# Sample loads reissued by step, scaling of sample probabilities as a step of its own, and a last layer norm with the residual in PSUM

## The chip, the cores and the metric

The kernel runs on one core of one Trainium2 chip. The metric is the device time of one launch in microseconds (us). The engines are TensorE (PE, with PEld its weight loads), VectorE (DVE), ScalarE (ACT) and GpSimd (POOL). SyncE (SP) computes nothing and issues most transfers; POOL issues some as well. Each engine runs its own instructions in program order and waits on semaphores for the others.

## The reference

One layer of a decoder step for a prompt of 512 tokens and 8 sample sequences of 8 new tokens each with a past of 256 (576 tokens in all, 1024 features, float32). Cut to what the change touches:

```python
z = x @ w_in                                        # columns split among mixers and gates
y_conv, y_dil, y_nsa = conv(z), dilated_attention(z, caches), sparse_attention(z, caches)
mix = (sum(sigmoid(g_b) * (y_b @ P_b) for b in branches)) @ w_out
x = layer_norm(x * ALPHA + mix, ln1_g, ln1_b)
ple = sigmoid(x @ ple_gate) * (p_l @ ple_proj)
ffn = moe_ffn(x)                                    # two of 16 experts per token, weighed
x = layer_norm(x * ALPHA + ffn + ple, ln2_g, ln2_b) # last layer norm
```

## The kernel before, in words

The program is written out by hand, engine by engine. In order of time: projections (to about 370 us), prompt attention in 24 pairs of heads and query tiles (to 526), sample attention (526 to 691), gates and branch products (691 to 860), output product, first layer norm and routing (to 1027), the 16 experts (to 1385), and the last layer norm.

**The sample stage.** The list `SAMPLE_STEPS` (`sample_steps`, line 232) is walked by PE, ACT, DVE and SP alike; each does its own part of every step. Steps are `keys` (PE turns the cached keys of sequence n, half b), `scores` (units 0 to 5: one of dilated attention and two of sparse attention in each half of the sequences), `turn` (PE turns the probabilities), `sums` (probabilities times values), `turn_sums`, and `early`. An early step is a *filler*: half a product of a later stage, eight chunks (16 PE passes, the gate of the convolution branch) or four (8 passes, its branch product), which keeps PE busy. Fillers 0 and 1 run among the last prompt pairs, 2 to 31 in the list. After a filler of 8 passes DVE multiplies gate and product (line 1938).

Before, DVE scales the probabilities of a unit (`scale_probs`, lines 1964 to 1979) at the unit's `turn` step. PE's turn (line 1200) waits for it.

SP loads by the same list. `load_keys(n)` (line 815, six transfers, two buffers) waits until the keys two sequences earlier are turned. `load_nsa_values(n)` (line 824, five transfers) brings the cached and new values of sequence n. `load_early(c)` (line 831) brings the weights of fillers 4c to 4c + 3. Before the list, SP issues keys 0 and 1, then keys 2, values 0 and 1, keys 3, values 2 and 3. The prompt probabilities' buffers, which keys and values overlie, come free pair by pair.

Behind the last sums' turn SP issues the branch weights (lines 890 to 894); PE's first branch product (through line 982) waits for them.

**The end.** Each expert's rows go to `y_d` in DRAM. POOL waits for all stores, reads the count that says whether an expert has more than 128 tokens, branches (line 2428), and gathers each token's two rows back, for five tiles of tokens (the last with 64 rows), by two transfers a tile (line 2421). PE weighs and adds them with diagonal matrices into PSUM (line 1505). DVE adds that to the residual `res` in SBUF (line 2278), takes mean and variance (lines 2056 to 2059), ACT the root; DVE forms the reciprocal and the bias (lines 2284 and 2285), ACT normalises (line 1775), DVE multiplies by the gain (line 2266), and POOL adds the bias (line 2414; DVE does so for the last tile, line 2271). SP stores each tile.

Of the kernel before, what the change touches and what calls it, by code (L numbers as in the profile page):

```python
# [231 lines left out]
def sample_steps():  # L232
# [28 lines left out]
    with_early(("scores", 4, 0))  # L261
    with_early(("turn", 3, 0))
    with_early(("scores", 5, 0))
    with_early(("sums", 3, 0), ("turn", 4, 0))
    with_early(("turn_sums", 3, 0), ("sums", 4, 0), ("turn", 5, 0))
    with_early(("turn_sums", 4, 0), ("sums", 5, 0))
# [62 lines left out]
def bass_hybrid_decoder_step_kernel(nc, A, C, O):  # L329
# [26 lines left out]
    with ctx:  # L356
# [62 lines left out]
        new_nsa_v = [view(o, 256) for o in (14336, 14592, 48640, 35480)]  # L419
# [139 lines left out]
        diag_ready, weighed, added = sem("diag_ready"), sem("weighed"), sem("added")  # L559
        rstd_ready, normalized, gained = sem("rstd_ready"), sem("normalized"), sem("gained")  # L560
# [11 lines left out]
        combined, last_combined, y_out = sem("combined"), sem("last_combined"), sem("y_out")  # L572
# [161 lines left out]
        def _(sp):  # L734
# [230 lines left out]
            for i in range(NT):  # L965
                if i < NT - 1:
                    sp.wait_ge(combined, i + 1)
                else:
                    sp.wait_ge(last_combined, 1)
# [7 lines left out]
        def _(pe):  # L977
# [309 lines left out]
            for step in range(N_PAIRS + 1):  # L1287
                if step < N_PAIRS:
                    pair_scores(step, 4, 6)
                turn_part(step, 0)  # L1290
# [3 lines left out]
                if step == N_PAIRS:  # L1294
                    pe.wait_ge(pair_read, 6 * N_PAIRS)
                    early_product(0)
# [14 lines left out]
            for kind, a, b in SAMPLE_STEPS:  # L1311
# [10 lines left out]
                else:  # L1322
# [156 lines left out]
            with pe.If(most > P):  # L1479
# [3 lines left out]
                with pe.Fori(1, N_BLOCK - N_EXP + 1) as b:  # L1483
# [10 lines left out]
                    down_product(0).then_inc(over["down"], 1)  # L1494


            pe.wait_ge(diag_ready, 1)
            for i in range(NT):
                m = token_rows(i)
                pe.wait_ge(picked_in[i], 32)  # L1500
                if i >= 4:
                    pe.wait_ge(added, i - 3)
                for h in range(2):
                    for j in range(2):
                        mm = nc.tensor.matmul(bank(i, h)[0:m, :], gate_diag[0:m, j, i, 0:m],
                                              picked[i][j][0:m, 512 * h:512 * h + 512], start=(j == 0), stop=(j == 1))
                mm.then_inc(weighed, 1)

# [3 lines left out]
        def _(act):  # L1512
# [258 lines left out]
            for i in range(NT):  # L1771
                root(NT + i)
                act.wait_ge(rstd_ready, i + 1)
                x = res[0:token_rows(i), i, :]
                nc.scalar.activation(x, x, ACT.Identity, bias=lnsd[0:token_rows(i), 3:4], scale=lnsd[0:token_rows(i), 2:3])\
# [5 lines left out]
        def _(dve):  # L1781
# [255 lines left out]
            for kind, a, b in SAMPLE_STEPS:  # L2037
# [4 lines left out]
                elif kind == "turn":  # L2042
# [9 lines left out]
            def row_statistics(i, x):  # L2052

                m = token_rows(i)
                for h in range(2):
                    ins = v.bn_stats(lnst[0:m, 6 * h:6 * h + 6], x[0:m, 512 * h:512 * h + 512])
# [4 lines left out]
            def layer_norm(i, x):  # L2061

                m = token_rows(i)
                row_statistics(i, x)
# [198 lines left out]
            def gain(i):  # L2263
                x = res[0:token_rows(i), i, :]
                dve.wait_ge(normalized, i + 1)
                ins = v.tensor_tensor(x, x, ln[0:token_rows(i), 2, :], ALU.mult)
                if i < NT - 1:
                    ins.then_inc(gained, 1)
                    return
                link(ins)  # L2270
                v.tensor_tensor(x, x, ln[0:token_rows(i), 3, :], ALU.add).then_inc(last_combined, 1)
# [214 lines left out]
```

## Time and profile before

| what | value |
|---|---|
| median of 3 runs | 1441.61 us (1440.65 to 1443.88) |
| profiled execution, own time | 1443.43 us, span 1441.6 us |
| mean granted clock of TensorE | 0.972 of 2.4 GHz |
| PE busy, of the span | 1349.7 us (94%) |
| DVE busy | 356.1 us (25%) |
| ACT, POOL busy | 235.7 us (16%), 118.7 us (8%) |

The profile shows one execution. A row of a timeline gives start, length, engine, line, operation and count, and in square brackets how long the engine had stood idle before and what ended that. The chain of waits is followed back from the last instruction; the time outside PE's part of it is what something else set.

### The profile page before, as it was taken

Reading aid. Unit: us, or ns where it says so; the run is one execution under the profiler, and the core shown is the slowest. Engines: PE = TensorE matmul, PEld = TensorE weight load, DVE = VectorE, ACT = ScalarE, POOL = GpSimd, SP = SyncE. Lnnn points to the kernel's source line nnn. Section 1 sums busy time; section 2 is a strip of 40 time slices with the busy share of each in tenths; the row PEclk is TensorE's granted clock in tenths of the full one; section 3 lists DMA queues with packets and bytes.
Section 4 is the critical chain, followed back from the end, with each engine's and each line's share of the span. In section 5 each row is a group of like instructions: output and inputs, shape, how many; then the busy total and the mean of one; then the engine's idle time right before and its main releaser. Section 6 shows DMA issues by size and latency. Waiting matters only on the chain.

```text
span 1441.6 us, 14900 instructions
## 1 busy us (share of the span) xinstructions
PE 1349.7 (94%) x5847; PEld 842.1 (58%) x5847; DVE 356.1 (25%) x1000; ACT 235.7 (16%) x562; POOL 118.7 (8%) x182
## 2 busy tenths in 40 slices
PE   7999999999899996898999999999999999999963
PEld 4777557777666674575777774454444444444421
DVE  1130003110568731222111113541111111111118
ACT  1001000000477831322000000010000000000002
POOL 1000001010400030300000000003000000000022
PEclk9999999999899997999999999999999999999986
DMA  9963313522220054532902008230599999999442
GB/s 271 104 125 76 117 55 129 137 76 96 84 58 1 2 161 118 155 95 83 260 1 117 1 1 310 91 129 17 179 357 327 346 331 327 349 327 339 160 154 72
DMA packets 127796, 221.18 MB, mean 153 GB/s; under 512 B 19440, under 2 KB 65456, under 8 KB 127573
## 3 DMA queue, kind: packets, MB, share of 16 engines
q1 hardware_dynamic: 112710, 179.78, 37.6%
q0 software_dynamic: 15024, 40.54, 10.8%
q8 instruction: 43, 0.70, 0.2%
q14 instruction: 19, 0.16, 0.0%
HBM read 194.41 MB, written 24.27 MB: 152 GB/s over the span
## 4 chain that ended last, share of the span: by engine, by line
PE 87%; DVE 5%; SPq 2%; DMA 2%; issue 2%; ACT 1%; POOL 0%; POOLq 0%; DVEq 0%; ACTq 0%
PE ps L982 29%; PE ps L1408 15%; PE ps L593 9%; PE ps L1420 8%; PE ps L1282 6%; PE ps L1032 4%; PE ps L1112 3%; PE ps L1147 3%; PE ps L1123 2%; PE ps L1069 1%; PE ps L1402 1%; DMA arena<-c_pick_dram 1%; PE ps L1217 1%; DVE arena L2285 1%; PE ps L1257 1%
## 5 line engine op out<-in xcount | busy, mean ns | idle before, releaser
L982 PE MATMUL ps<-arena 128*128 128x288 f32 x1696 | 415.3, 407 | 0.6 <-DVE arena L1938 0.5
L982 PEld LDWEIGHTS ps<-arena 128*128 128x128 f32 x1696 | 322.4, 191 | 90.2 <-DVE arena L1938 1.0
L1408 PE MATMUL ps<-arena 128*128 128x512 f32 x512 | 226.9, 597 | 1.9 <-DVE arena L2197 1.9
L1408 PEld LDWEIGHTS ps<-arena 128*128 128x128 f32 x512 | 96.7, 192 | 117.9 <-issue 117.9
L593 PE MATMUL ps<-arena 128*128 128x512 f32 (+3 forms) x456 | 152.4, 546 | 1.9 <-DVE arena L2159 1.7
L593 PEld LDWEIGHTS ps<-arena 128*128 128x128 f32 (+1 forms) x456 | 67.4, 173 | 82.6 <-issue 81.3
L1420 PE MATMUL ps<-arena 128*128 128x512 f32 x256 | 112.6, 593 | 0.9 <-DVE arena L2200 0.9
L1282 PE MATMUL ps<-arena 128*128 128x288 f32 x384 | 101.2, 415 | 10.7 <-DMA arena<-w_branch_conv_dram 10.7
L1282 PEld LDWEIGHTS ps<-arena 128*128 128x128 f32 x384 | 72.1, 194 | 32.0 <-DMA arena<-w_branch_conv_dram 11.1
L1420 PEld LDWEIGHTS ps<-arena 128*128 128x128 f32 x256 | 47.5, 190 | 55.2 <-issue 54.0
L1032 PE MATMUL ps<-arena 128*128 128x384 f32 (+1 forms) x192 | 63.9, 494 | 0.0
L1112 PE MATMUL ps<-arena 64*128 64x256 f32 (+4 forms) x288 | 56.2, 447 | 4.2 <-DVE arena L1894 2.6
L1894 DVE CUSTOM_DVE_ANT_0 arena<-ps,arena 128x31 f32<-128x31 f32 (+4 forms) x144 | 52.7, 407 | 11.4 <-PE ps L1123 6.2
L1032 PEld LDWEIGHTS ps<-arena 128*128 128x128 f32 x192 | 36.3, 190 | 26.6 <-issue 10.0
L1583 ACT COPY arena<-ps 128x512 f32<-128x512 f32 (+1 forms) x84 | 42.9, 535 | 36.6 <-PE ps L1123 36.4
L1123 PE MATMUL ps<-arena 128*128 128x128 f32 (+1 forms) x300 | 45.7, 284 | 3.2 <-ACT arena L1583 2.6
L2158 DVE TENSOR_TENSOR arena<-arena,ps 128x576 f32<-128x576 f32 x16 | 12.1, 754 | 148.2 <-PE ps L982 148.2
L1147 PE MATMUL ps<-arena 128*64 128x128 f32 (+1 forms) x600 | 46.0, 284 | 0.8 <-ACT arena L1583 0.8
L1573 ACT ACTIVATE arena<-arena 128x31 f32<-128x31 f32 (+4 forms) x96 | 45.5, 476 | 0.6 <-DVE arena L1894 0.6
L1123 PEld LDWEIGHTS ps<-arena 128*128 128x128 f32 (+1 forms) x300 | 31.3, 138 | 20.4 <-ACT arena L1583 10.9
L1147 PEld LDWEIGHTS ps<-arena 128*64 128x64 f32 (+1 forms) x600 | 31.8, 137 | 15.5 <-issue 10.1
L1112 PEld LDWEIGHTS ps<-arena 64*128 64x128 f32 x288 | 27.8, 193 | 18.3 <-issue 9.5
(243 smaller groups left out, 888.5 us busy)
## 6 DMA issues: line engine op xcount, KB each, us to landing
arena<-expert_w_gate_dram SPq DMA_DIRECT2D x16, 2048.0 KB, 9.5
arena<-expert_w_up_dram SPq DMA_DIRECT2D x16, 2048.0 KB, 8.6
arena<-expert_w_down_dram SPq DMA_DIRECT2D x16, 2048.0 KB, 9.8
arena<-w_in_dram SPq DMA_DIRECT2D x7, 1536.0 KB, 7.8
arena<-w_in_dram SPq DMA_DIRECT2D x8, 1024.0 KB, 12.9
y_d<-arena POOLq DMA_DIRECT2D x16, 512.0 KB, 8.5
arena<-w_in_dram SPq DMA_DIRECT2D x3, 2048.0 KB, 17.4
arena<-x_prompt_dram SPq DMA_DIRECT2D x8, 512.0 KB, 9.1
```

Of the source, the lines that this page charges most:

```text
L593: return lambda k: nc.tensor.matmul(product_rows(n, i, h)[:, 0:w], lhs(k)[:, i * P:i * P + m], rhs(k, h), start=(k == 0), stop=(k == chunk ...
L982: mm = nc.tensor.matmul(bank(n, b)[:, 0:HALF], lhs(k), rhs[:, k, b * HALF:(b + 1) * HALF], start=(k == 0), stop=(k == chunks - 1))
L1032: mm = nc.tensor.matmul(bank(n, 0)[0:m, 0:w], xT[:, k, i * P:i * P + m], slot[:, k, :], start=(k == 0), stop=(k == KC - 1))
L1112: nc.tensor.matmul(ps[:, n % 4, 0:w], query, keys, start=True, stop=True).then_inc(pair_scored, 1)
L1123: mm = nc.tensor.transpose(turn_bank(n)[0:w, (2 * x + r) * P:(2 * x + r + 1) * P], pair_seg(v, r, s, a, w), ident)
L1147: mm = nc.tensor.matmul(dst[r * DH:r * DH + DH, 0:P], vals, part[0:w, 2 * x + r, :], start=(f == 0 and x == 0), stop=(f == len(fills) - 1 ...
L1282: mm = nc.tensor.matmul(dst, lhs[:, k, :], rhs[:, k, b * HALF:(b + 1) * HALF], start=(k == 0), stop=(k == chunks - 1))
L1408: mm = nc.tensor.matmul(ps[:, 2 + j, :], xgT[s][:, k, :], w[:, k, :], start=(k == 0), stop=(k == KC - 1))
L1420: mm = nc.tensor.matmul(ps[:, 5 + h, :], hT[:, k, :], w[:, k, 512 * h:512 * h + 512], start=(k == 0), stop=(k == 3))
L1573: nc.scalar.activation(seg, seg, ACT.Exp, bias=top[:, r, s:s + 1], scale=-1.0, accum_out=total[:, r, s:s + 1]).then_inc(pair_exp, 1)
L1583: nc.scalar.copy(ring[x % RING][0:w, 0:wide, :], turn_bank(n)[0:w, 0:wide * P].rearrange("p (a q) -> p a q", q=P)).then_inc(act_turned, 1)
L1894: nc.vector.tensor_tensor_reduce(v_out, ps[:, n % 4, 0:w], pair_table(v, r, s, w), 1.0, CLAMP, ALU.add, ALU.min, top[:, r, s:s + 1]).then_ ...
```

## The change

- **List:** `scale` is a step of its own. For units 0, 1, 3 and 4 it follows the scores of the next unit; for units 2 and 5 it stands ahead of the sums of units 0 and 3. The step of the last turned sums but one and of the last sums is split, with a filler between.
- **SP:** values 0 are issued behind keys 0, values 1 and 2 behind keys 1, values 3 after the last pair, keys 2 to 7 at the second `keys` step of the sequence two before. The new values lie at other addresses.
- **PE at the last pair:** filler 0 stands ahead of the last pair's first turn.
- **End:** PE copies `res` into PSUM by an identity matrix and accumulates the weighed rows on top. Statistics and normalisation read PSUM. DVE does gain and bias of all tiles. POOL reads the count and branches before it waits for the stores.

```diff
     with_early(("scores", 0, 0))
-    with_early(("scores", 1, 0))
+    with_early(("scores", 1, 0), ("scale", 0, 0))
     with_early(("turn", 0, 0))
-    with_early(("scores", 2, 0))
-    with_early(("sums", 0, 0), ("keys", 4, 0))
+    with_early(("scores", 2, 0), ("scale", 1, 0))
+    with_early(("scale", 2, 0), ("sums", 0, 0), ("keys", 4, 0))
...
-    with_early(("turn_sums", 4, 0), ("sums", 5, 0))
+    with_early(("turn_sums", 4, 0))
+    with_early(("sums", 5, 0))
     with_early(("turn_sums", 5, 0))
...
-        new_nsa_v = [view(o, 256) for o in (14336, 14592, 48640, 35480)]
+        new_nsa_v = [view(o, 256) for o in (35480, 48640, 38648, 14336)]
...
             load_keys(0)
+            load_nsa_values(0)
             sp.wait_ge(turned, pair_turned(N_PAIRS - 2))
             load_keys(1)
+            load_nsa_values(1)
+            load_nsa_values(2)
             sp.wait_ge(pair_read, 6 * N_PAIRS)
             sp.wait_ge(keys_kept, 1)
             sp.wait_ge(turned, pair_turned(N_PAIRS - 1))
-            load_keys(2)
-            for n in range(2):
-                load_nsa_values(n)
-            load_keys(3)
-            for n in range(2, 4):
-                load_nsa_values(n)
+            load_nsa_values(3)
             for kind, a, b in SAMPLE_STEPS:
...
-                elif kind == "scores" and a in (1, 2):
-                    load_keys(a + 3)
-                elif kind == "keys" and b == 1 and 4 <= a < 6:
+                elif kind == "keys" and b == 1 and a < 6:
                     load_keys(a + 2)
...
+                if step == N_PAIRS:
+                    pe.wait_ge(pair_read, 6 * N_PAIRS)
+                    early_product(0)
                 turn_part(step, 0)
                 sum_part(step - 1, 2)
...
+            pe.wait_ge(act_y, N_EXP)
+            pe.wait_ge(dve_y, N_EXP)
...
+            def residual(i):
+                m = token_rows(i)
+                for h in range(2):
+                    nc.tensor.matmul(bank(i, h)[0:m, :], ident[0:m, 0:m], res[0:m, i, 512 * h:512 * h + 512],
+                                     start=True, stop=False)
+            for i in range(4):
+                residual(i)
             pe.wait_ge(diag_ready, 1)
             for i in range(NT):
                 m = token_rows(i)
+                if i >= 4:
+                    pe.wait_ge(normalized, i - 3)
+                    residual(i)
                 pe.wait_ge(picked_in[i], 32)
...
-                elif kind == "turn":
+                elif kind == "scale":
                     scale_probs(a)
...
-                x = res[0:m, i, :]
-                xh = x.rearrange("p (h c) -> p h c", h=2)
-                v.tensor_tensor(xh, xh, pair(i)[0:m], ALU.add).then_inc(added, 1)
-                dve.wait_ge(added, i + 1)
-                row_statistics(i, x)
+                row_statistics(i, [bank(i, h) for h in range(2)])
                 if i:
                     gain(i - 1)
...
             most = pool.value_load(count_i[0:1, :], min_val=0, max_val=TOK)
             with pool.If(most > P):
+                all_stored()
...
             with pool.Else():
+                all_stored()
                 pick_rows(y_d[0:N_EXP * P])
```

Three places show how instructions moved. Line numbers of the changed program differ by up to 9 from those before.

SP's queue just ahead of the weights of fillers 8 to 11 (`w_in`, `w_branch_conv`); `cache_dil_w` opens a key load, `cache_nsa_win` alone a value load, and `arena<-arena` closes one. Before:

```order
L653 DMA arena<-cache_nsa_win_dram 128x2x128
...
L813 DMA arena<-cache_nsa_kv_dram 128x128
...
L828 DMA arena<-arena 8x128 x2
L834 DMA arena<-w_in_dram 128x8x128 [waits early_filled]
L836 DMA arena<-w_branch_conv_dram 128x4x128
```

and in the changed program:

```order
L829 DMA arena<-arena 8x128 x2
L654 DMA arena<-cache_dil_w_dram 128x256 [waits turned]
L654 DMA arena<-cache_dil_w_dram 128x2x256 x2
L654 DMA arena<-cache_nsa_win_dram 128x2x128
...
L814 DMA arena<-cache_nsa_kv_dram 128x128
L835 DMA arena<-w_in_dram 128x8x128 [waits early_filled]
L837 DMA arena<-w_branch_conv_dram 128x4x128
L654 DMA arena<-cache_dil_w_dram 128x256 [waits turned]
```

Before, these weights stand behind both key loads and all four value loads; now behind the values and keys 2, and ahead of keys 3.

DVE around the scaling of unit 0 (`L1957`, now `L1966`: biased scores; `L1938`, now `L1947`: the multiply behind a filler; `L1978`, now `L1987`: the scaling). Before:

```order
L1957 ISA arena<-ps,arena 128x264
L1957 ISA arena 128x1
L1938 TENSOR_TENSOR arena<-arena,ps 128x288
L1971 RECIPROCAL arena<-arena 128x1
L1978 TENSOR_SCALAR arena<-arena 128x664
```

and in the changed program:

```order
L1966 ISA arena<-ps,arena 128x264
L1966 ISA arena 128x1
L1980 RECIPROCAL arena<-arena 128x1
L1987 TENSOR_SCALAR arena<-arena 128x664
L1947 TENSOR_TENSOR arena<-arena,ps 128x288
```

The scaling has moved ahead of the multiply.

PE at the end of the sample stage (`L1267`, now `L1261`: turned sums; `L1257`, now `L1251`: sums; `L1282`, now `L1276`: fillers; `L982`, now `L976`: gates and branches). Before:

```order
L1267 MATMUL ps<-arena 128x128
L1257 MATMUL ps<-arena 64x128 x14
L1282 MATMUL ps<-arena 128x288 x8
L1267 MATMUL ps<-arena 128x128
L1282 MATMUL ps<-arena 128x288 x16
L982 MATMUL ps<-arena 128x288 x352
```

and in the changed program:

```order
L1261 MATMUL ps<-arena 128x128
L1276 MATMUL ps<-arena 128x288 x8
L1251 MATMUL ps<-arena 64x128 x14
L1276 MATMUL ps<-arena 128x288 x8
L1261 MATMUL ps<-arena 128x128
L1276 MATMUL ps<-arena 128x288 x8
L976 MATMUL ps<-arena 128x288 x352
```

A filler has moved from behind the last turned sums to a place ahead of the last sums.

## Rows read from the trace of the kernel before

**Rows 1.** The page's part 4: the chain that ended last, by engine.

```profile
PE 87%; DVE 5%; SPq 2%; DMA 2%; issue 2%; ACT 1%; POOL 0%; POOLq 0%; DVEq 0%; ACTq 0%
```

**Rows 2.** Waits of PE, 500 to 692 us: in total, times, longest.

```profile
PE ps L1282 <- DMA arena<-w_branch_conv_dram: 10.7, 1, 10.7
PE ps L1200 <- DVE arena L1978: 9.5, 6, 1.9
```

**Rows 3.** Timeline of SP's queue, 440 to 640 us: start, length, what.

```profile
505.76 1.34 SPq L653 DMA_DIRECT2D arena<-cache_dil_w_dram  x3
...
530.42 1.33 SPq L653 DMA_DIRECT2D arena<-cache_dil_w_dram  x3
...
534.96 0.44 SPq L653 DMA_DIRECT2D arena<-cache_nsa_win_dram  x1
...
543.91 1.42 SPq L653 DMA_DIRECT2D arena<-cache_dil_w_dram  x3
...
546.81 1.50 SPq L813 DMA_DIRECT2D arena<-cache_nsa_kv_dram  x2
...
557.28 0.58 SPq L836 DMA_DIRECT2D arena<-w_branch_conv_dram  x1
```

**Rows 4.** Timeline of PE, 500 to 570 us; in brackets the idle time before.

```profile
549.80 1.54 PE L1217 MATMUL ps<-arena 128*128 128x128 f32 x6 [2.83 <-DMA arena<-cache_nsa_kv_dram]
562.05 6.20 PE L1282 MATMUL ps<-arena 128*128 128x288 f32 x16 [10.70 <-DMA arena<-w_branch_conv_dram]
```

**Rows 5.** The same timeline at the last prompt pair.

```profile
511.95 0.38 PE L1123 MATMUL ps<-arena 128*31 128x128 f32 x2 [0.81 <-ACT arena L1583]
```

**Rows 6.** Timeline of DVE around the first scaling.

```profile
581.00 0.45 DVE L1938 TENSOR_TENSOR arena<-arena,ps 128x288 f32<-128x288 f32 x1 [1.69 <-PE ps L1282]
```

**Rows 7.** Chain at the stage's end, then the issues of line 894 and their landing.

```profile
682.74 7.78 PE ps L1282 x32
...
691.05 8.03 PE ps L982 x32
...
L894 SPq DMA_DIRECT2D arena<-w_branch_nsa_dram x2: 641/683/725, 683.7 to 684.5; - x2
...
DMA to landing us min/median/max: 10.3/12.4/14.6
```

**Rows 8.** Chain from 1377 us, then lines 2285 and 2414 (ns min/median/max, first and last start).

```profile
1377.21 7.15 PE ps L1420 x16
1385.63 2.90 DMA y_d<-arena
...
1390.36 0.99 POOL arena L2421
...
1391.66 5.47 DMA arena<-y_d,arena
...
1397.26 6.29 PE ps L1505 x8
...
1420.09 1.14 DVE arena L2278
...
1422.97 1.13 DVE arena L2266
...
1432.98 1.25 ACT arena L1775
...
L2285 DVE SCALAR_TENSOR_TENSOR arena<-arena x5: 159/2325/2337, 1407.0 to 1430.6; 128x1 f32<-128x1 f32 x4, 64x1 f32<-64x1 f32 x1
...
L2414 POOL TENSOR_TENSOR arena<-arena x4: 2337/2337/2342, 1411.3 to 1430.6; 128x1024 f32<-128x1024 f32 x4
```

**Rows 9.** Busy time by stretch: PE, PEld, DVE, ACT, POOL, then granted clock, DMA share, GB/s.

```profile
515.00:520.00 5.00, 5.00 (x29) 3.83 (x28) 0.00 (x0) 1.07 (x2) 4.97 (x8) 1.00 1.02 329
548.00:550.00 2.00, 0.20 (x1) 0.20 (x2) 0.00 (x0) 0.00 (x0) 0.00 (x0) 0.79 0.43 123
1388.00:1390.00 2.00, 0.00 (x0) 0.00 (x0) 0.00 (x0) 0.00 (x0) 0.00 (x0) 0.71 0.01 2
```

More of the change, by code:

```diff
@@ L260, in sample_steps @@
     with_early(("scores", 3, 0))
-    with_early(("scores", 4, 0))
+    with_early(("scores", 4, 0), ("scale", 3, 0))
     with_early(("turn", 3, 0))
-    with_early(("scores", 5, 0))
-    with_early(("sums", 3, 0), ("turn", 4, 0))
+    with_early(("scores", 5, 0), ("scale", 4, 0))
+    with_early(("scale", 5, 0), ("sums", 3, 0), ("turn", 4, 0))
     with_early(("turn_sums", 3, 0), ("sums", 4, 0), ("turn", 5, 0))
-    with_early(("turn_sums", 4, 0), ("sums", 5, 0))
+    with_early(("turn_sums", 4, 0))
+    with_early(("sums", 5, 0))
     with_early(("turn_sums", 5, 0))
@@ L1293, in _ @@
                     pair_scores(step + 1, 0, 2)
-                if step == N_PAIRS:
-                    pe.wait_ge(pair_read, 6 * N_PAIRS)
-                    early_product(0)
                 turn_part(step, 1)
@@ L1321, in _ @@
                     turn_sums(a)
-                else:
+                elif kind == "early":
                     early_product(a)
@@ L1494, in _ @@
                     down_product(0).then_inc(over["down"], 1)
+                pe.wait_ge(over["act_y"], N_BLOCK - N_EXP)
+                pe.wait_ge(over["dve_y"], N_BLOCK - N_EXP)
+            pe.wait_ge(act_y, N_EXP)
+            pe.wait_ge(dve_y, N_EXP)
+            pe.wait_ge(dve_later, l_dve)
+            def residual(i):
[5 more added lines that the diff above has]
+                residual(i)
             pe.wait_ge(diag_ready, 1)
@@ L1505, in _ @@
                         mm = nc.tensor.matmul(bank(i, h)[0:m, :], gate_diag[0:m, j, i, 0:m],
-                                              picked[i][j][0:m, 512 * h:512 * h + 512], start=(j == 0), stop=(j == 1))
+                                              picked[i][j][0:m, 512 * h:512 * h + 512], start=False, stop=(j == 1))
                 mm.then_inc(weighed, 1)
@@ L1773, in _ @@
                 act.wait_ge(rstd_ready, i + 1)
-                x = res[0:token_rows(i), i, :]
-                nc.scalar.activation(x, x, ACT.Identity, bias=lnsd[0:token_rows(i), 3:4], scale=lnsd[0:token_rows(i), 2:3])\
+                m = token_rows(i)
+                nc.scalar.activation(res[0:m, i, :].rearrange("p (h c) -> p h c", h=2), pair(i)[0:m], ACT.Identity,
+                                     bias=lnsd[0:m, 3:4], scale=lnsd[0:m, 2:3])\
                   .then_inc(normalized, 1)
@@ L2063, in layer_norm @@
                 m = token_rows(i)
-                row_statistics(i, x)
+                row_statistics(i, [x[:, 512 * h:512 * h + 512] for h in range(2)])
                 dve.wait_ge(sqrt_ready, PLACE[i] + 1)
@@ L2265, in gain @@
                 dve.wait_ge(normalized, i + 1)
[L2266 to L2271, printed above, removed]
+                link(v.tensor_tensor(x, x, ln[0:token_rows(i), 2, :], ALU.mult))
+                v.tensor_tensor(x, x, ln[0:token_rows(i), 3, :], ALU.add).then_inc(combined, 1)
             for i in range(NT):
@@ L2407, in _, with all_stored @@
                 pool.dma_start(y_d[e * P:(e + 1) * P, :], y_exp[e % 2]).then_inc(y_stored[e % 2], 16)
-            pool.wait_ge(y_stored[0], 16 * N_EXP // 2)
-            pool.wait_ge(y_stored[1], 16 * N_EXP // 2)
-            def shift(i):
-                pool.wait_ge(gained, i + 1)
-                nc.gpsimd.tensor_tensor(res[:, i, :], res[:, i, :], ln[:, 3, :], ALU.add).then_inc(combined, 1)
+            def all_stored():
+                pool.wait_ge(y_stored[0], 16 * N_EXP // 2)
+                pool.wait_ge(y_stored[1], 16 * N_EXP // 2)
             def pick_rows(written):
@@ L2423, in pick_rows @@
                             .then_inc(picked_in[i], 16)
-                for i in range(NT - 1):
-                    shift(i)
             most = pool.value_load(count_i[0:1, :], min_val=0, max_val=TOK)
             with pool.If(most > P):
+                all_stored()
                 with pool.Fori(1, N_BLOCK - N_EXP + 1) as b:
```

16 lines of the change are left out of this document (5 added, 11 removed).

## The prediction

> **What bounds the kernel now.** I read the chain of waits first. PE carries 87% of it [rows 1], so a change pays where PE stands still, and behind the last product, where VectorE (DVE) takes over. The table of PE's waits in the sample stage is led by 10.7 us once for a branch weight and 9.5 us in six waits for the scaling of probabilities, the longest 1.9 [rows 2]; PE's timeline adds 2.83 us for a key load [rows 4]. The SP queue's timeline tells why the two DMA waits exist [rows 3]. SP gets free at 530.42 and issues in program order: keys of sequence 2 (4.5 us of issuing, to 534.96), values 0 and 1 (8.95 us for two), keys 3 at 543.91, values 2 and 3, and only at 557.28 the branch weight that filler 8 wants. PE ran dry at 546.97 (549.80 less 2.83), and its first 16 passes after the second wait took 6.20 us [rows 4], where 32 passes of the same shape take 8.03 us [rows 7]. The row of that stretch shows the granted clock falling from 2.4 to 1.2 GHz about 2 us after PE had stopped [rows 9].
>
> The tail is read from the chain behind 1385 and from the two lines that stretch it [rows 8]. DVE's one-column instruction of line 2285 needs 0.16 us when alone and 2.33 beside POOL's add of line 2414, which takes 2.34: DVE stands still while POOL works. Four POOL adds from 1411.3 to 1430.6 give a period of 6.43 us a tile.
>
> **Loads by step.** Value loads 0, 1 and 2 go ahead of keys 2, right after the key load whose buffer they follow. With 4.5 us an issue block [rows 3]: keys 0 from 505.76, values 0 to 514.9, keys 1 to 519.4, values 1 and 2 to 528.5, values 3 to 533, keys 2 to 537.5, the branch weight's pair to 538.7, keys 3 to 543.2. A key load was usable 1.5 us after its last issue block ended (546.81 + 1.50 against PE's start at 549.80) [rows 3, 4], so keys 2 land at 539.0 and keys 3 at 544.7. The weight landed 4.8 us after its issue (557.28 to 562.05), now 543. PE, 0.8 us earlier by the next paragraph, wants keys 3 at 546.2 and keys 2 some 5.5 us before that (two fillers of 8 passes at 2.0 and two turns), at 540.7; the weight comes after keys 3. All are in time, with 1.5 us to spare. The waits of 2.83 and 10.70 go. So does the half clock behind them: 6.20 less 4.02 is 2.2, and half of the 1.54 us of the six turns is 0.8. Sum **-16.5**. Keys 4 and 5 are now issued by the turns of keys 2 and 3, earlier than before; every load after them keeps its place.
>
> **First filler ahead of the last turns.** PE stands for 0.81 us at 511.95 on ScalarE, with the filler only behind that [rows 5]. The filler needs the last pair's scores read, which is so by then. **-0.8** (0 to -1.5). The last turns come some 4 us later on PE, but SP is still busy with values 2 then.
>
> **Scaling a step of its own.** Before, DVE scales unit 0 only after the filler's gating multiply of 0.45 us at 581.00, and so after PE's filler [rows 6]; PE's turn waits for both. Now the scaling stands right behind the next unit's biased scores, while PE is in that filler. For the third unit of each half it stands ahead of the sums instead of behind them. All six waits go: **-9.5** [rows 2] (-6 if some meet ScalarE's exponentials instead). DVE gets no new work, and no filler waits longer, as its multiply follows less than 1 us of scaling in a filler of 2 us.
>
> **What is late next.** The list now has a filler between the last turned sums but one and the last sums. Only two fillers of 8 passes are left behind the last turn, where there was one of 16 and two of 8. That turn ends at 682.74, the fillers behind it took 7.78 us, the next gate product starts at 691.05 and takes 8.03 [rows 7]: the first branch product stood 16.4 us behind the turn. The turn's sums also release SP's loads of the branch weights. The last of these is issued at 684.5 and lands 14.6 us later, at 699.1, 16.4 us after the turn [rows 7]. There is no slack at all, and half of the 7.78 us moves ahead of the turn. PE will stand for **3.9 us** at the first branch product. The clock fell 2 us after a stop in the one row of such a wait [rows 9], so I add 2.1, the price it had at 562. **+6.0** (0 if the weights come sooner, 3.9 if the clock holds).
>
> **The tail.** POOL now reads the overflow count and branches before it waits for the last stores. Its rows go from the landing at 1388.53 to the first gather at 1390.36, 1.8 us of which 0.9 is the read and branch [rows 8]; I take 1.3. PE's copies of the residual into PSUM, 16 passes for four tiles, fit into its wait for the gathers, which now ends at 1397.13 (1391.66 + 5.47): at 0.45 us a pass (7.15 for 16) from about 1385.3 they end near 1392.4, 3.4 us before gathers that land at 1395.8 [rows 8]. Whether they keep the clock up is open: the row at 548 shows it falling about 2 us after the stop, that at 1388 over 4 us after PE's last expert product (1377.21 + 7.15) [rows 8, 9]. A gap of 3.4 lies between; I take the dearer case, the fall, and leave the first product at 6.29 us. Per tile, DVE loses the add of 1.14 and the 2.17 beside POOL and gains a second gain step, 1.22 like the first: 6.43 - 1.14 - 2.17 + 1.22 = 4.3, with handovers 4.4. Tile 0's sums stand at 1402.3, tile 1's product is ready 3.5 us later (8 passes at the full clock), four tiles of 4.4 end at 1423.4, and the last normalisation (1.25) with its two steps (2.5) at 1427.2, against 1436.7 (1432.98 + 1.25 + 2.5): **-9.5** (-12.4 with the clock up, -8 without POOL's 1.3). Tile 4's residual waits for tile 0's normalisation, long done by then.
>
> Statistics and normalisation now read PSUM. DVE's add with one PSUM input takes 1.14 in the chain, its SBUF multiply 1.13 [rows 8], so I price this at zero. The Trainium skill, "VectorE: DVE Perf Modes", section "The TRN2 errata — SBUF-src ops pay a fixed extra latency per instruction", states 120 fixed cycles from PSUM against 58 from SBUF; an estimate by that page is 0.065 us for each of ten statistics, 0.65 us, a sum of -8.8 for the tail, inside my bounds.
>
> **Sum:** -16.5 - 0.8 - 9.5 + 6.0 - 9.5 = -30.3, on the profiled execution's own 1443.43 (span 1441.6): 1413.1. The median of the runs is 1.8 lower, so I forecast **1411** there; less than 0.2% (2.9 us) could not be told from no change. Its own range, from both clocks held (-2.1, -2.9) to a lost microsecond or two, is 1406 to 1414.
>
> **Rivals.**
> - The branch weights come in time or the clock holds at both places: 1405 or 1406, together 1400 to 1402. For it: the clock once held for over 4 us. Against: the landing at 699.1 left no slack. 0.25.
> - A new wait at keys 2 or 3 replaces the old one. The margin is 1.5 us, and the values are loaded while the 16 DMA engines are full (share 1.02, 329 GB/s from 515 to 520) [rows 9]. Three value loads of 0.26 MB are 2.3 us at that rate; a miss of 0.8 with 2.2 of half clock makes 1414, twice that 1417. The Trainium skill, "DMA: Bandwidth & Descriptors", section "Issuing engines are not separate DMA queues", says that DMAs of SP and POOL share the same 16 engines and interleave. By that rule the new loads and POOL's delay each other; no row here shows both together. 0.13.
> - The scaling step doesn't free PE, since the exponentials or the emptying of turn banks end last: 1411 + 9.5 = 1420. All six waits are put down to DVE's scaling as the last to end [rows 2], which speaks against it. 0.07.
> - Gains given back behind the stage: another queue's load, tied to a time and not to PE, is late: around 1441. In the experts PE waits for no weights. 0.03.
> - Slower: the granted clock stays at 1.2 GHz through the sample stage, some 140 us of products that would double. It decides from 60 us spent low (30 us lost, a mean clock near 0.8 between 526 and 691). It falls only after stops here, and the change takes stops away: 0.02; 1445 to 1550.
> - The forecast: 0.50.
>
> **Numbers.** Faster: all but the last two, and a rest for mishaps: 0.95; same 0.03, slower 0.02. The range takes in the first three cases and leaves out the last two and the corners: 1402 to 1420.
>
> **What would show it.** Right: no PE wait for early weights or keys between 540 and 565; none for scaling; a PE wait of about 4 us for the branch weights at the first branch product; DVE's one-column step at 0.16 us throughout; a tile period near 4.4 us. Wrong: a wait for keys 2, PE waits for ScalarE in the turns, statistics much slower from PSUM, or weights that land before the gate product ends.

## Result and the profile after

The changed kernel takes **1406.84 us** (median of 4 runs, 1405.39 to 1407.27), beside it the kernel before 1442.74 (4 runs): ratio 0.9741, 95% interval 0.9719 to 0.9762. The forecast was 1411, 1402 to 1420. The profiled execution of the changed kernel took 1406.56 us, its span 1404.9, against 1443.43 and 1441.6.

The chain by engine, part 4 of the page, against [rows 1]; PE's share rises, since what went was time in which PE stood or which lay behind it:

```profile
PE 90%; DVE 4%; DMA 3%; issue 1%; SPq 1%; ACT 1%; POOL 0%; DVEq 0%; POOLq 0%; ACTq 0%
```

PE's waits from 500 to 700 us, against [rows 2]: the 10.7 us for the filler's weight and the six waits for the scaling are gone, and one new wait leads:

```profile
PE ps L976 <- DMA arena<-w_branch_nsa_dram: 4.6, 1, 4.6
PE ps L1141 <- ACT arena L1591: 0.8, 2, 0.5
PE ps L976 <- DVE arena L1947: 0.5, 1, 0.5
```

The timeline of SP's queue, against [rows 3]: values 0, 1 and 3 begin at 506.43, 515.50 and 524.30, keys 2 at 528.61, the filler's weights at 533.57, and the last piece of keys 3 is issued by 538.41. In the kernel before, that weight was issued at 557.28.

```profile
506.43 0.44 SPq L654 DMA_DIRECT2D arena<-cache_nsa_win_dram  x1
...
515.50 0.68 SPq L654 DMA_DIRECT2D arena<-cache_nsa_win_dram  x1
...
524.30 0.40 SPq L654 DMA_DIRECT2D arena<-cache_nsa_win_dram  x1
...
528.61 1.42 SPq L654 DMA_DIRECT2D arena<-cache_dil_w_dram  x3
...
533.57 0.58 SPq L837 DMA_DIRECT2D arena<-w_branch_conv_dram  x1
...
536.94 1.47 SPq L814 DMA_DIRECT2D arena<-cache_nsa_kv_dram  x2
```

PE's timeline, against [rows 4, 5, 7]: the first filler fills the place of the 0.81 us wait (507.26), keys 3 and filler 8 start without a wait (542.08, 542.73), and the first branch product waits for its weights (670.84):

```profile
507.26 4.05 PE L1276 MATMUL ps<-arena 128*128 128x288 f32 x16
...
542.08 0.82 PE L1211 MATMUL ps<-arena 128*128 128x128 f32 x6
542.73 4.05 PE L1276 MATMUL ps<-arena 128*128 128x288 f32 x16
...
658.25 8.03 PE L976 MATMUL ps<-arena 128*128 128x288 f32 x32 [0.55 <-DVE arena L1947]
670.84 19.35 PE L976 MATMUL ps<-arena 128*128 128x288 f32 x70 [4.56 <-DMA arena<-w_branch_nsa_dram]
```

Busy time and granted clock around that wait (stretch, its length, PE busy, clock as a share of 2.4 GHz, DMA share, GB/s): PE stops at 666.28, and the clock goes to 1.2 GHz before 670 and comes back before 676:

```profile
666.00:668.00 2.00, 0.28 (x2) 1.00 1.04 203
668.00:670.00 2.00, 0.00 (x0) 0.58 1.01 219
670.00:672.00 2.00, 1.16 (x3) 0.50 1.10 348
672.00:674.00 2.00, 2.00 (x6) 0.50 1.10 349
674.00:676.00 2.00, 2.00 (x8) 0.72 1.10 348
```

The chain in the tail, against [rows 8]: POOL issues its first gather 0.82 us after the landing at 1364.32 (before 1.83), line 2286 (before 2285) takes 0.16 us throughout, and a tile's statistics follow the last tile's by some 4.30 us (1380.55, then 1384.85 by DVE's timeline), where it was 6.43:

```profile
1361.42 2.90 DMA y_d<-arena
...
1365.14 0.99 POOL arena L2419
...
1366.44 5.40 DMA arena<-y_d,arena
...
1371.98 8.55 PE ps L1514 x16
...
1380.55 1.31 DVE arena L2065 x2
...
1382.28 1.14 DVE arena L2275
...
1383.45 1.22 DVE arena L2276
...
1384.78 0.16 DVE arena L2286
```

To put the difference in its places I cut each trace at four points that every kernel has: the first product of 128x288; the product in the last prompt pair that waits 0.24 us for DVE (507.95 before, 504.23 after); the first gate product behind the sample stage (691.05, 658.25); the start of the last expert product (1377.21, 1353.00); then the end of the span. Lengths in us:

| stretch | before | after | difference | forecast |
|---|---|---|---|---|
| start to first product | 27.15 | 23.49 | -3.66 | 0 |
| to the last prompt pair | 480.80 | 480.74 | -0.06 | 0 |
| to the first gate product (sample stage) | 183.10 | 154.02 | -29.08 | -26.8 |
| to the last expert product | 686.16 | 694.75 | +8.59 | +6.0 |
| tail | 64.39 | 51.90 | -12.49 | -9.5 |
| sum | 1441.6 | 1404.9 | -36.70 | -30.3 |

### The profile page after: what moved, and what is told of

Read it like the earlier page. It is cut to its first block, busy times and chain, and to the rows that moved or that the text cites. A ratio compares the mean times of both kernels' runs of the same rounds, so it can differ in the third digit from the quotient of the medians.

```text
span 1404.9 us, 14932 instructions
## 1 busy us (share of the span) xinstructions
PE 1352.6 (96%) x5867; PEld 842.9 (60%) x5867; DVE 346.5 (25%) x999; ACT 235.4 (17%) x562; POOL 109.5 (8%) x178
## 4 chain that ended last, share of the span: by engine, by line
PE 90%; DVE 4%; DMA 3%; issue 1%; SPq 1%; ACT 1%; POOL 0%; DVEq 0%; POOLq 0%; ACTq 0%
PE ps L976 29%; PE ps L1402 16%; PE ps L594 9%; PE ps L1414 8%; PE ps L1276 6%; PE ps L1026 5%; PE ps L1106 3%; PE ps L1141 3%; PE ps L1117 3%; PE ps L1063 1%; DMA arena<-w_branch_nsa_dram 1%; PE ps L1396 1%; PE ps L1211 1%; DMA arena<-c_pick_dram 1%; PE ps L1251 1%
## 5 line engine op out<-in xcount | busy, mean ns | idle before, releaser
L976 PE MATMUL ps<-arena 128*128 128x288 f32 x1696 | 417.3, 409 | 5.1 <-DMA arena<-w_branch_nsa_dram 4.6
L976 PEld LDWEIGHTS ps<-arena 128*128 128x128 f32 x1696 | 323.7, 191 | 95.5 <-DMA arena<-w_branch_nsa_dram 5.0
L1276 PE MATMUL ps<-arena 128*128 128x288 f32 x384 | 99.0, 408 | 0.0
L1276 PEld LDWEIGHTS ps<-arena 128*128 128x128 f32 x384 | 70.5, 190 | 20.0 <-issue 2.8
L2167 DVE TENSOR_TENSOR arena<-arena,ps 128x576 f32<-128x576 f32 x16 | 12.1, 754 | 154.8 <-PE ps L976 154.8
```

The costliest lines, as they stand in the source:

```text
L976: mm = nc.tensor.matmul(bank(n, b)[:, 0:HALF], lhs(k), rhs[:, k, b * HALF:(b + 1) * HALF], start=(k == 0), stop=(k == chunks - 1))
L1276: mm = nc.tensor.matmul(dst, lhs[:, k, :], rhs[:, k, b * HALF:(b + 1) * HALF], start=(k == 0), stop=(k == chunks - 1))
```

## Experiments

Each run has a kernel before on the same chip beside it; "ratio" is to that. The same cuts of all traces, in us:

| kernel | first product | to last pair | sample stage | to last expert product | tail |
|---|---|---|---|---|---|
| e1_loads | 24.91 | 480.06 | 168.54 | 688.94 | 64.35 |
| e2_scale | 25.96 | 481.24 | 172.62 | 684.51 | 64.27 |
| e3_tail | 25.42 | 481.33 | 185.89 | 685.34 | 51.82 |
| e4_nosplit | 23.78 | 481.49 | 154.02 | 686.50 | 51.91 |
| e5_own_sem | 26.64 | 481.07 | 154.57 | 683.55 | 52.97 |
| e6_late_count | 23.13 | 480.66 | 155.47 | 692.99 | 54.05 |
| e7_nofirst | 26.91 | 481.56 | 155.03 | 695.85 | 51.95 |
| e8_refill | 26.00 | 479.48 | 154.03 | 686.25 | 51.64 |
| e9_pool_adds | 27.00 | 480.97 | 154.03 | 694.63 | 58.77 |

**The loads alone.** The kernel before with the diff's pieces in the SP block and the new addresses, no others:

```
 load_keys(0)
+load_nsa_values(0)
...
 load_keys(1)
+load_nsa_values(1)
+load_nsa_values(2)
...
-elif kind == "scores" and a in (1, 2):
-    load_keys(a + 3)
-elif kind == "keys" and b == 1 and 4 <= a < 6:
+elif kind == "keys" and b == 1 and a < 6:
     load_keys(a + 2)
```

> The kernel before with the new order of loads alone (keys 2 to 5 issued by the keys steps, each value load behind the key load whose buffer it follows, the value rows' new addresses). My theory, from the sum of the prediction: the two waits for a DMA (2.83 and 10.70 us) and the half clock behind them go, 16.5 us less than before, about 1426; its trace shows no PE wait for keys 3 or for a branch weight between 540 and 565 us, and the six waits for the scaling stay at about 9.5 us. First rival: PE comes earlier to the next buffer and stands there instead (keys 2, 3 or 4, a value load), so that less than 10 us are won. Second rival: the loads are worth more than 16.5 because the clock dips behind them were larger than I counted, 18 us or more.

Measured: 1427.37 us (4 runs), ratio 0.9886 (0.9854 to 0.9918), so 17.0 us by the medians (before: 1444.35), with an interval of 12 to 21. PE's waits from 500 to 700 us in its trace:

```profile
PE ps L1196 <- DVE arena L1974: 9.5, 6, 1.9
...
PE ps L978 <- DMA arena<-w_branch_nsa_dram: 0.6, 1, 0.6
```

No wait for keys or for the filler's weight is left, and the scaling waits are whole: the theory holds and the first rival falls. The second, 18 us or more, the interval doesn't exclude; the traces speak against it: the sample stage is 14.6 us shorter than in the profile of before, and 17.4 shorter than in e3's, where that stage is as before. The next paragraph shows why these two differ. The 0.6 us for the branch weights confirms that there was no slack.

**The scaling alone.** The kernel before with the list's "scale" entries and the branch for them in DVE and PE, without the split of the last entry:

```
-with_early(("scores", 1, 0))
+with_early(("scores", 1, 0), ("scale", 0, 0))
...
-elif kind == "turn":
+elif kind == "scale":
     scale_probs(a)
```

> The kernel before with the scaling of the probabilities as a step of its own, the rest as before. My theory: PE's six waits for the scaling go and nothing takes their place, 9.5 us by the waits alone and up to 10.6 with a start-up of 0.17 us behind each, so 1432 to 1433; the two DMA waits of 2.8 and 10.7 us stay. Rival: PE's turns then meet ScalarE's exponentials or the filler's gating multiply, and between 0 and 5 us are won (1438 to 1443), with new PE waits at the turns or at the gate fillers.

Measured: 1432.28 us (6 runs), ratio 0.9915 (0.9886 to 0.9944): 12.1 us, with an interval of 8 to 16. All six waits are gone and the two DMA waits stay:

```profile
PE ps L1282 <- DMA arena<-w_branch_conv_dram: 11.4, 1, 11.4
PE ps L1217 <- DMA arena<-cache_nsa_kv_dram: 2.9, 1, 2.9
```

The stage got 10.5 us shorter than in the profile of before and 13.3 shorter than in e3's; with the loads in place (e1 against the changed kernel, less the 1.0 of the first filler, below) the scaling is worth 13.5. So it is worth more than its waits. Six start-ups are 1.0: where PE doesn't wait, what follows a row of 2.21 us starts 2.04 us behind its start, and a wait adds those 0.17 us to its own length. The rest is the clock: in e1, where the short waits are the only long stops of the stage, it fell twice behind them (columns as above):

```profile
592.00:594.00 2.00, 1.55 (x7) 0.61 1.16 315
594.00:596.00 2.00, 2.00 (x5) 0.54 0.75 194
646.00:648.00 2.00, 0.91 (x5) 0.76 0.00 0
648.00:650.00 2.00, 2.00 (x8) 0.50 0.00 0
650.00:652.00 2.00, 2.00 (x12) 0.89 0.00 0
```

Each fall is 1.7 us of lost clock ((0.39 + 0.46) x 2, and (0.24 + 0.50 + 0.11) x 2), a little less where PE stood anyway. The second one in e1's timeline of PE:

```profile
647.09 1.67 PE L1196 MATMUL ps<-arena 128*15 128x128 f32 x7 [1.82 <-DVE arena L1974]
648.55 3.05 PE L1278 MATMUL ps<-arena 128*128 128x288 f32 x8
```

and the same products in the changed kernel's:

```profile
635.20 0.94 PE L1194 MATMUL ps<-arena 128*15 128x128 f32 x7
635.97 2.11 PE L1276 MATMUL ps<-arena 128*128 128x288 f32 x8
```

That is 1.7 us; the first fall costs 1.5 by the same comparison. 9.5 + 1.0 + 3.2 is 13.7, against the 13.5 measured. The profile of before has one such fall behind scaling waits (at 610), which costs 1.0; e3's has two (at 611 and 666), 2.8 together. With DMA waits that are 0.8 us longer (11.3 and 3.0 instead of 10.7 and 2.8), that is most of the 2.8 us by which e3's stage is longer with the same code in it.

**The tail alone.** The kernel before with the new tail:

```
+for i in range(4):
+    residual(i)
...
-v.tensor_tensor(xh, xh, pair(i)[0:m], ALU.add).then_inc(added, 1)
-row_statistics(i, x)
+row_statistics(i, [bank(i, h) for h in range(2)])
...
-nc.gpsimd.tensor_tensor(res[:, i, :], res[:, i, :], ln[:, 3, :], ALU.add)
+v.tensor_tensor(x, x, ln[0:token_rows(i), 3, :], ALU.add)
```

> The kernel before with the new tail alone (residual copied into PSUM by PE, statistics and normalisation read from PSUM, both gain steps on VectorE, POOL branching before it waits for the last stores). The changed kernel's trace gave 12.5 us from the last expert product to the end of the span. My theory: 11.0 of them are the tail's own (1.0 to the gathers, 1.0 from the clock that is still up at the first sums, 1.2 for the residual add, and the tile period of 4.30 instead of 6.43), so 1430 to 1432, and the 1.5 us behind the last VectorE instruction are scatter or go with it. Rival: the tail is worth only the 9.5 I predicted, since the clock's phase at the first products differs from kernel to kernel: 1433.

Measured: 1431.65 us (5 runs), ratio 0.9922 (0.9899 to 0.9945). Its tail is 51.82 us, that of the changed kernel 51.90, that of before and of the two kernels with the old tail 64.27 to 64.39. So the tail is worth 12.5 us by itself, and the rival's 9.5 falls. The stretch from the issue of the last store to the end of the span is 4.8 to 4.9 us in the three old tails and 3.4 in this one: the 1.5 us that I had thought might be scatter belong to the change.

**The split of the last list entry undone**, in the changed kernel:

```
-with_early(("turn_sums", 4, 0))
-with_early(("sums", 5, 0))
+with_early(("turn_sums", 4, 0), ("sums", 5, 0))
```

> The changed kernel with its last list entries as they were: the last turned sums but one and the last sums stand together again, so three fillers (of 8, 16 and 16 passes) follow the last turn's sums instead of fewer. My theory: the stop of 4.56 us at the first branch product and the 2.1 us of half clock behind it come from this split, which took a filler of 4 us from behind the turn that releases the branch weights; without it the weights land as PE ends the first gate product, and the stop is under 1 us: 6.7 us less than the changed kernel's 1406.8 at most, 1400 to 1402. Rival one: the loads themselves have become slower (the new order leaves the queues fuller), the stop stays at 3 us or more and the time at 1405 to 1407. Rival two: a new PE wait at the last sums, which the filler had covered, takes 1 to 4 us back.

Measured: 1401.18 us (5 runs), ratio 0.9706 (0.9686 to 0.9727). The sample stage is as long as in the changed kernel (154.02), so the last sums met no new wait. PE's timeline runs on through the branch products:

```profile
659.29 41.01 PE L975 MATMUL ps<-arena 128*128 128x288 f32 x168 [0.55 <-DVE arena L1946]
```

The last branch weight is issued at 652.7, 6.6 us ahead of the gate product, and lands 14.2 us later at 666.9, 0.4 us before PE wants it (659.29 + 8.03). In the changed kernel it is issued only 2.7 us ahead of it (655.6 against 658.25): the 3.9 us are the filler of 16 passes. Both rivals fall. The stretch behind is 8.3 us shorter, 6.7 of them the wait and its half clock; the other 1.6 are told below.

**A semaphore of its own for the first branch weight**, in the changed kernel:

```
-sp.dma_start(w_dil, ...).then_inc(merge_w_in, 16)
+sp.dma_start(w_dil, ...).then_inc(merge_w_in[0], 16)
...
-pe.wait_ge(merge_w_in, 48)
+pe.wait_ge(merge_w_in[b - 1], 16 * b)
```

> The changed kernel with a semaphore of its own for the dilated branch's weight, so that the first branch product waits for that load alone and the second one for the two loads of the other weight. In the changed kernel's trace the first weight is issued at 654.39 and lands 5.3 us later, at 659.7, while PE wants it at 666.28; the other two land by 671, and the second branch product comes some 10 us behind the first. My theory: no stop at either product and no half clock, 6.7 us less than the changed kernel's 1406.8: about 1400. Rival one: the landing of the first load is not what the trace's median says, since its queue shares the 16 engines with the gate weights behind it; a stop of 1 to 4 us stays: 1402 to 1405. Rival two: later stages take the gain back: the same time as the changed kernel.

Measured: 1398.58 us (5 runs), ratio 0.9697 (0.9676 to 0.9719). The first weight lands 5.4 us after its issue at 658.4, and PE runs through:

```profile
662.28 38.10 PE L976 MATMUL ps<-arena 128*128 128x288 f32 x156 [0.55 <-DVE arena L1947]
```

The theory holds: no stop and no half clock, 6.7 us. The stretch to the last expert product is 11.2 us shorter than in the changed kernel, more than the theory has; 2.8 of the rest are the first 40 products of the experts (1.07 and 13.97 us here, 1.94 and 15.87 there), where the clock didn't fall in this trace. In the tail, 52.97 us here, it was low for longer in the first gathered products, and 1.1 us went.

**The first filler back behind the last turns**, in the changed kernel: its diff's lines at `early_product(0)` undone.

> The changed kernel with its first filler back behind the last prompt pair's turns. My theory: PE stops again for about 0.8 us for ScalarE ahead of those turns, and the time rises by 0.8 to 1.1 us, 0.06 to 0.08%: not to be told from the changed kernel by its time, but seen in the trace as one wait of 0.8 us near 508. Rival: the move hid more than that wait, since what follows it (the first loads of keys and values) is tied to those turns: 2 us or more.

Measured: 1408.06 us (5 runs), ratio 0.9752 (0.9734 to 0.9769), by its time not to be told from the changed kernel. The wait is back, and the sample stage is 155.03 us, 1.0 longer than in e4, e8 and the changed kernel, so the rival of 2 us or more falls:

```profile
512.46 0.38 PE L1117 MATMUL ps<-arena 128*31 128x128 f32 x2 [0.81 <-ACT arena L1591]
```

**PE kept busy while it waits for the gathers.** On top of the weight's own semaphore, the copies of the first two tiles are made twice, the second over the first:

```
+for i in range(2):
+    residual(i, True)
 for i in range(4):
     residual(i)
```

> The kernel with the weight's own semaphore, and in the tail PE copies the residual of the first two tiles into PSUM twice: 8 more passes of 0.44 us, which fill 3.5 of the 3.9 us in which it waits for the first gathered rows. They compute nothing new. My theory: in the changed kernel the clock fell to 1.2 GHz in that wait, and its first 16 passes behind it took 8.55 us where 16 passes of the same shape take 7.1; with the wait filled the clock stays up, tile 1's statistics start up to 1.6 us earlier, and the tail from the last expert product to the end of the span takes 50.3 instead of 51.9 us: 1.6 us less than the kernel with the semaphore alone. Rival one: the clock falls all the same, since what came before (13 us with little work) decides: no change. Rival two: the added passes end behind the landing and hold the first product up: up to 1 us slower.

Measured: **1397.94 us** (5 runs, 1394.51 to 1399.40), ratio 0.9676 (0.9657 to 0.9695), the lowest median of all and, with an interval that doesn't meet the 0.9719 to 0.9762 of the changed kernel, faster than both kernels of this case. Against e5, which has the semaphore alone, it is 0.6 us and not clear of the scatter (1398.38 to 1404.48 there); what the copies are worth is read from the tail. The timeline of PE and DVE in its tail:

```profile
1353.72 10.54 PE L1500 MATMUL ps<-arena 128*128 128x512 f32 x24 [0.83 <-ACT arena L1736]
1364.45 7.20 PE L1516 MATMUL ps<-arena 128*128 128x512 f32 x16 [0.19 <-DMA arena<-y_d,arena]
1368.16 1.30 DVE L2067 BATCH_NORM_STATS2 arena<-ps 128x6 f32<-128x512 f32 x2 [14.54 <-PE ps L1516]
...
1372.05 3.70 PE L1516 MATMUL ps<-arena 128*128 128x512 f32 x8 [0.39 <-DMA arena<-y_d,arena]
...
1376.89 3.70 PE L1516 MATMUL ps<-arena 128*128 128x512 f32 x8 [1.14 <-DMA arena<-y_d,arena]
...
1385.92 1.29 DVE L2067 BATCH_NORM_STATS2 arena<-ps 64x6 f32<-64x512 f32 x2 [0.90 <-PE ps L1516]
```

The clock held at 2.4 GHz from 1360 to 1386, and the first 16 passes took 7.20 us instead of 8.55: the theory's mechanism is right, and both rivals fall. But its price is not. The first statistics start 1.7 us earlier, counted from the last expert product, than in the changed kernel (22.40 against 24.12) and 2.8 earlier than in e5 (25.24); the last ones only 0.3 and 1.4 earlier (40.16 against 40.45 and 41.57). With PE that much faster, tiles 2 and 3 wait for their own gathers (0.39 and 1.14 us), and DVE waits for PE ahead of the last two statistics (0.26 and 0.90): the gathers are the next bound of the tail, 51.64 us instead of the 50.3 I expected.

**POOL waits for the stores before it reads the count**, in the changed kernel: the call of `all_stored()` stands ahead of the read and the branch.

> The changed kernel with POOL waiting for the last stores before it reads the overflow count and branches, as before. My theory: from the last expert product to the first gather's issue 13.15 us as in the kernel before, instead of 12.14; everything behind it a microsecond later, so a tail of 52.9 instead of 51.9 us. With the time of the whole, 1407.8, it can't be told from the changed kernel's 1406.8; the trace's tail tells it. Rival: the early branch is worth less, because the gathered rows, not the first issue, set the pace: a tail of 51.9 to 52.3.

Measured: 1408.76 us (4 runs), ratio 0.9762 (0.9727 to 0.9797). The first gather is issued 13.14 us after the last expert product (1365.39 less 1352.25), as expected:

```profile
1365.39 0.99 POOL L2419 DMA_INDIRECT arena<-y_d,arena  x1 [4.19 <-issue]
```

The tail is 54.05 us, not 52.9: PE stood longer for the gathers (4.58 us), and its clock stayed at 1.2 GHz to past 1376 where it was back before that in the changed kernel, so that the first tile's statistics stand 26.29 us behind the last expert product (1378.54 - 1352.25), the second's 29.72, where the changed kernel has 24.12 and 27.55. A microsecond of waiting cost two; the second is the longer half clock, which e5 and e9 have too without the added wait. The rival falls.

Its sample stage is 1.4 us longer than the changed kernel's, with the same code in it. The timelines of SP and PE tell why:

```profile
515.06 1.56 SPq L654 DMA_DIRECT2D arena<-cache_nsa_win_dram  x1
...
529.03 2.61 SPq L654 DMA_DIRECT2D arena<-cache_dil_w_dram  x3
```

```profile
543.03 0.87 PE L1211 MATMUL ps<-arena 128*128 128x128 f32 x6 [1.24 <-DMA arena<-cache_nsa_kv_dram]
```

The first issue of values 1 took 1.56 us, 0.68 in the changed kernel, and the first three of keys 2 took 2.61 instead of 1.42, so keys 3 followed 2.0 us later, counted from the last prompt pair, and PE waited 1.24 us for them. In the first case the DMA engines were full (share 1.02 at 322 GB/s from 515 to 520); in the second they were not (0.02 from 529 to 530), and what stretched that issue stays open.

**The second gain step back on POOL**, in the changed kernel, residual and statistics in PSUM as changed:

```
-v.tensor_tensor(x, x, ln[0:token_rows(i), 3, :], ALU.add).then_inc(combined, 1)
+ins.then_inc(gained, 1)
...
+nc.gpsimd.tensor_tensor(res[:, i, :], res[:, i, :], ln[:, 3, :], ALU.add)
```

> The changed kernel with the second gain step (the add of the bias) of the first four tiles back on POOL, the residual and the statistics in PSUM as changed. My theory, from the trace of before: VectorE's one-column step behind the gain stands beside POOL's add and takes 2.33 us instead of 0.16, so the tile period is 4.30 - 1.22 + 2.17 = 5.25 us; it does so for four tiles, and the tail takes 51.9 + 3.8 = 55.7 us: 1410.6. Rival: the stretch came from the residual add that this kernel no longer has on VectorE, or POOL's add falls beside another instruction now; then the period goes to 3.1 to 3.6 us and the tail gets shorter than 51.9.

Measured: 1413.85 us (4 runs), ratio 0.9792 (0.9756 to 0.9827). DVE's timeline, second tile to the third:

```profile
1388.60 0.16 DVE L2292 RECIPROCAL arena<-arena 128x1 f32<-128x1 f32 x1
1388.79 2.34 DVE L2293 SCALAR_TENSOR_TENSOR arena<-arena 128x1 f32<-128x1 f32 x1
1391.05 1.28 DVE L2068 BATCH_NORM_STATS2 arena<-ps 128x6 f32<-128x512 f32 x2
```

and the last of POOL's four adds, 0.02 us ahead of DVE's last one-column step at 1404.38, which takes 2.32:

```profile
1404.36 2.34 POOL L2423 TENSOR_TENSOR arena<-arena 128x1024 f32<-128x1024 f32 x1 [2.84 <-DVE arena L2278]
```

The period is 5.20 us (1396.25 - 1391.05) where 5.25 was expected, and the rival falls. The tail is 58.77, 3.1 more than the 55.7 expected: 51.90, four periods longer by 0.9 (3.6), 1.6 from a longer half clock at the first products, and 1.5 at the end, where the stretch from the last store's issue to the end of the span is again 4.9 us. So that 1.5 us goes with the adds on POOL; the last section shows how.

## Why the prediction was right, and by how much its terms were off

- **Loads, forecast -16.5: right.** Alone they give 17.0 by the medians and 14.6 or 17.4 by the traces, according to the falls of the clock in the one compared with. In the pair of traces the two waits are 13.5, and the products behind them are 2.9 shorter (6.20 against 4.05, 1.54 against 0.82): 16.4. The weight met PE as worked out in every kernel with the new order. So did keys 2 and 3 but once: in e6 SP's issues stretched by 2.1 us, 0.9 of it while the DMA engines were full, more than the margin of 1.5. The rival of a wait at keys 3 is thus real, but small (1.24 us), and absent from the changed kernel's own trace. Beside POOL's loads the new ones landed about as before: from 495 to 545 us the 256 KB pieces took a median of 3.2 us on SP's queue (3.0 before) and 5.2 on POOL's (5.7).
- **First filler, -0.8: right**, 1.0 measured: the wait of 0.81 and a start-up.
- **Scaling, -9.5: too small.** The step that failed is "All six waits go: -9.5". The sum put a price on the half clock behind the two long waits and none on that behind the six short ones. Start-ups (1.0) and the falls (1.0 for the one in the profile of before, 3.2 for the two in e1) make it 11.5 to 13.7. With 16.4 for the loads and 1.0 for the filler, 11.5 gives 28.9 of the stage's 29.08.
- **Branch weights, +6.0: right in place and kind**, 6.7 measured: a wait of 4.56 instead of 3.9, as the last load took 15.2 us to land instead of 14.6, and 2.1 us of half clock, as forecast. e4 shows that the split of the list makes it; e5 removes it with the split in place. The four kernels with split and shared semaphore have 4.6 to 4.9 us.
- **Router, not in the sum: +1.6.** Behind its wait of 2.8 us on DVE, which neither kernel changes, the router's 32 passes ran at 0.41 us in the profile of before and at 0.69 in that of after. The rows of line 1362 before and of line 1356 after (ns min/median/max, first and last start):

```profile
L1362 PE MATMUL ps<-arena x32: 403/406/430, 943.4 to 945.2; 128*32 128x288 f32 x32
```

```profile
L1356 PE MATMUL ps<-arena x32: 407/687/688, 917.6 to 921.0; 128*32 128x288 f32 x32
```

  e2, e4 and e8 have the quick form, the others the slow one, or most of it, with the same code there. Whether the clock falls inside that wait differs from trace to trace.
- **Tail, -9.5: too small**, 12.5 in every kernel that has it whole, bar the clock at the first products. Three terms: "leave the first product at 6.29 us" (5.1 in the changed kernel, where the clock came back sooner; 6.1 in e5, so the dearer case that I took occurs too), 1.2; the period, 4.30 instead of 4.4, and a last normalisation of 1.20, together 0.5; and 1.5 us behind the last store, a term that the sum didn't have (POOL's closing DRAIN, last section). POOL's earlier branch gave 1.0 instead of the 1.3 that I took, nearer to the 0.9 that the prediction itself read for it; that takes 0.3 of these 3.2 back. PE's copies ended 3.8 us ahead of the gathers, forecast 3.4, and the clock fell in that gap (0.86 from 1370 to 1372), as I took it.
- **PSUM as a source, priced at zero: right.** Two statistics take 1.29 us from PSUM and took 1.29 from SBUF before; ScalarE's normalisation 1.20 from PSUM, 1.24 from SBUF. By the Trainium skill, "VectorE: DVE Perf Modes", section "The TRN2 errata — SBUF-src ops pay a fixed extra latency per instruction", PSUM would have cost an estimated 0.65 us in ten statistics; the trace does not agree, and the measurement decides.
- **Start, not in the sum: -3.7.** Up to its first product the code is the same. The 11 traces have 23.1 to 27.2 us there; the profile of before had one of the longest and that of after one of the shortest. The changed kernel and its six variants alone have 23.1 to 27.0, so it is scatter, and it makes over half of the 6.4 us by which the spans differ more than forecast.

Sum over the spans: -3.7 start, -29.1 sample stage, +8.6 up to the tail, -12.5 tail. Without the start this pair of traces gives 33 us, some 3 us more than the forecast; the misses of scaling and tail go one way, those of weights and router the other. The medians of the runs give 35.9. Up to 1.8 us of what the pair shows less may be that the profile of before had one fall of the clock behind scaling waits where e3 had two (1.0 against 2.8); the rest isn't traced. None of the rivals took place whole: the weights were late, the clock fell, scaling freed PE, no later stage took the gain back. That 1406.84 lies next to the 1405 or 1406 of the first rival is luck: neither of its conditions held, and misses elsewhere add up to it.

## What to carry to other kernels

When a wait is removed, price the half clock behind it too, also behind stops of under 2 us that come in a row; and when a list is split, count what is moved ahead of an event that another queue waits for, since here 3.9 us of filler moved ahead of a turn cost 6.7. One semaphore for several loads makes the first user wait for the last of them: two semaphores took the wait away with the loads where they were. A fixed wait can be filled with passes that compute nothing, so that the clock holds for the step behind it, but look first at what comes next: in this tail the gathers took most of that gain back.

## What the runs showed of the hardware that I had not expected

- DVE's one-column instruction takes 0.16 us alone and 2.32 to 2.34 beside POOL's add of 2.34, in the kernel before and again in e9 after everything around it was changed. The add on DVE itself takes 1.22, so handing it to POOL costs DVE 2.17 to save 1.22.
- The end of the span came 4.8 to 4.9 us behind the last store's issue in the four kernels whose POOL adds up to the end, and 3.3 to 3.4 in those whose POOL ends with its gathers; the store itself lands 2.9 us after its issue in either. The views leave out the instruction that fills the difference, but the traces have it: POOL's closing DRAIN takes 10.50 us in each of the four (1430.86 to 1441.36 before, 1404.62 to 1415.12 in e9) and ends 1.5 us behind SP's own (1439.87, 1413.57) and 0.2 us ahead of the end of the span. In the changed kernel it ends at 1388.51, 16 us ahead of the end.
- The same stretch at the router takes 1.8 or 3.4 us in traces of kernels that don't differ there, and the start 23.1 to 27.2. So a single pair of spans of this kernel tells little below 4 us. A stretch cut between two products tells more: the sample stage of the changed kernel, e4, e8 and e9, with the same code but for the place of one filler in e4, is 154.02 to 154.03 us in each; in e5 and e6 a wait for keys (0.34 and 1.24 us) adds to it.
